# One hybrid decoder layer on one core: the down projection in seven products over two passes, small products reordered over the parts of the array, conditioning products in four column parts

## The diff under test

**Conditioning.** `m.cT` is padded with zeros to 32 columns, and product k is written to the partitions from 32 (k mod 4) on, so that four column parts of the array hold a partial sum each, over two products. The rows copied by ScalarE then cover 128 partitions, and the turning is a product with `m.fold`, a matrix of 128 by 9 that sums the four parts, instead of a transposition of nine rows.

**Small products.** In GLA the scores alternate between the two heads (that is, between the two halves of the array's rows), the four full products of a block stand together ahead of the four small ones, which alternate too, and the samples' sums have the loop over samples outside. In the samples stage the sums of lines 1489 and 1490 have the loop over key blocks outside and the samples inside.

**Down projection.** The work is cut into 24 steps (`STEPS`): two passes, each over half of the tokens of both halves (264 columns each), in a pass four pairs of output units, and for each pair three groups of hidden rows (8, 8 and 6 blocks, halves of h = 4, 4 and 3). Each step is a two by two block product done as seven products of h blocks by 264 columns each, which are summed in PSUM over the three groups. Four sums of weights and four sums of hidden rows stand for the operands of the seven products; VectorE makes both, and the hidden sums of a group are kept for the four units of a pass. VectorE joins the finished products into `m.hT` (seven additions for a pair of units), ScalarE copies the first product and squares the joined outputs, GpSimd adds the squares. A step's weights are one transfer of 1 MB (768 KB for h = 3) into two slots, in turn 4 and 5 or 0 and 1, asked for when the step before last has ended. ffn_up writes the hidden rows in another order of columns (n, h, t), so that a pass finds its halves. x2 comes back in sixteen pieces behind the weights of step 14. The tail reads and writes `m.hT` in place.

```diff
@@ ada_product, ada_turn, ada_rows @@
-        ins = pe.matmul(m.ps[0:NCOND, 7, 0:2 * P], m.cT[:, k, :], m.ring[:, 2 * pair:2 * pair + 2, k, :],
-                        start=k == 0, stop=k == KD - 1)
+        q = 32 * (k % 4)
+        ins = pe.matmul(m.ps[q:q + 32, 7, 0:2 * P], m.cT[:, k, :], m.ring[:, 2 * pair:2 * pair + 2, k, :],
+                        start=k < 4, stop=k >= KD - 4)
...
-        ins = pe.transpose(m.ps[:, 7, 256 + c * NCOND:256 + (c + 1) * NCOND], m.ada_rows[:, c * P:(c + 1) * P],
-                           m.ident[0:NCOND, 0:NCOND])
+        ins = pe.matmul(m.ps[:, 7, 256 + c * NCOND:256 + (c + 1) * NCOND], m.ada_rows[:, c * P:(c + 1) * P], m.fold[:, :],
+                        start=True, stop=True)
@@ stage_gla, TensorE @@
-                for hh in range(2):
-                    r = slice(64 * hh, 64 * hh + 64)
-                    out = ps[0:ST, 6 + hh, 0:P]
-                    for b in range(NB):
+                for b in range(NB):
+                    for hh in range(2):
+                        r = slice(64 * hh, 64 * hh + 64)
+                        out = ps[0:ST, 6 + hh, 0:P]
                         ins = pe.matmul(out, eiB[r, b * ST:(b + 1) * ST], S0[r, b, :], start=False, stop=b == NB - 1)
@@ stage_samples, TensorE @@
-                for b in range(BQ):
-                    out = ps[rows(b), 2, 0:GD]
...
+                    for j in range(KJ[br]):
+                        for b in range(BQ):
+                            pe.matmul(ps[rows(b), 2, 0:GD], PT[:, j, rows(b)],
+                                      kv[b][:, j, GD:2 * GD] if br == 1 else vw[:, b, j, :], start=j == 0, stop=False)
+                    for b in range(BQ):
+                        ins = pe.matmul(ps[rows(b), 2, 0:GD], PT[0:ST, 8, rows(b)], m.vtm[0:ST, QT, br - 1, :],
+                                        start=False, stop=True)
@@ load_down and the new class Down @@
+DOWN_ROWS = (0, FORE, KD)
+DOWN_K = (4, 4, 3)
+DOWN_SLOTS = (4, 0)
+STEPS = [(s, u, c) for s in range(2) for u in range(KD // 2) for c in range(3)]
...
+        self.a11, self.a12, self.a21, self.a22 = (w[:, 0:h, 0:P], w[:, h:2 * h, 0:P], w[:, 0:h, P:2 * P],
+                                                  w[:, h:2 * h, P:2 * P])
@@ stage_ffn_down, SP @@
+            for i in range(2, N_STEP):
+                sp.wait_ge(made, 7 * (i - 1))
+                load_down(sp, m, I, i)
+                if i == PA + 2:
+                    for k in range(KD):
+                        for h in range(2):
+                            sp.dma_start(x2(k, h), m.x2_kept[:, k, halves[h]]).then_inc(x2_in, 16)
@@ stage_ffn_down, TensorE @@
+            for i, (s, u, c) in enumerate(STEPS):
...
+                one(0, q.a11, q.b11)
+                freed(copied, n)
+                one(1, q.a12, q.b21)
+                pe.wait_ge(right, r + 3)
+                freed(joined, 7 * (n - 1) + 1)
+                one(2, q.a22, q.t4)
+                pe.wait_ge(left, 4 * i + 2)
+                freed(joined, 7 * (n - 1) + 7)
+                one(3, q.s2, q.t2)
+                one(4, q.s1, q.t1)
+                pe.wait_ge(left, 4 * i + 3)
+                pe.wait_ge(right, r + 4)
+                one(5, q.s3, q.t3)
+                pe.wait_ge(left, 4 * i + 4)
+                one(6, q.s4, q.b22)
@@ stage_ffn_down, VectorE @@
+            hidden(0)
+            weights(0)
+            hidden(1)
+            weights(1)
+            hidden(2)
+            for i, (s, u, c) in enumerate(STEPS):
+                if c == 2:
+                    join(i, True)
+                if i == PA - 2:
+                    hidden(PA)
+                if i in (PA, PA + 1):
+                    hidden(i + 1)
+                if 1 <= i < N_STEP - 1:
+                    weights(i + 1)
+                if c == 2:
+                    join(i, False)
```

264 lines of the change are left out of this document (159 added, 105 removed).

## What the kernel has to compute

```python
def block_forward(x, c, core, w_ada, b_ada, ..., w_ff_gate, w_ff_up, w_ff_down):
    mod = (c @ w_ada + b_ada)[:, None, :]                  # 9 rows, 6 * 1024 columns
    sh1, sc1, ga1, sh2, sc2, ga2 = jnp.split(mod, 6, axis=-1)
    h = rmsnorm(x, g_pre_mix) * (1 + sc1) + sh1
    z = h @ w_in                                           # queries, keys, values, gates
    ...
    o_cmp, o_slc, o_win, o_gla, states = core(q_n, kv_c, kv_s, kv_w, q_g, k_g, v_g, lg)
    ...                                                    # three softmax branches; gated linear attention (GLA)
    x = x + ga1 * rmsnorm(mix, g_post_mix)
    h = rmsnorm(x, g_pre_ffn) * (1 + sc2) + sh2
    f = (jax.nn.silu(h @ w_ff_gate) * (h @ w_ff_up)) @ w_ff_down   # 1024 -> 2816 -> 1024
    x = x + ga2 * rmsnorm(f, g_post_ffn)
    return x, states
```

## Baseline

| | |
|---|---|
| median of three runs | 2615.4 us (2615.34 to 2618.18) |
| the profiled execution | 2612.19 us |
| its span | 2610.6 us |
| TensorE busy | 2333.3 us, 89% of the span, 11508 instructions |
| VectorE, ScalarE, GpSimd busy | 743.2, 434.4, 475.9 us |
| mean granted clock of TensorE | 0.945 of full speed |

### Profiler output for the unedited kernel

One profiled execution on the slowest core, in us unless ns is written; L12 is line 12 of the kernel. 1 busy time (PEld: TensorE's weight loads), 2 busy tenths in 40 slices (PEclk: granted clock), 3 DMA queues, 4 the chain that ended last, 5 costly groups with the idle time before them and its releaser, 6 DMA issues. The chain is left out here.

```text
span 2610.6 us, 30362 instructions
## 1 busy us (share of the span) xinstructions
PE 2333.3 (89%) x11508; PEld 1725.3 (66%) x11508; DVE 743.2 (28%) x1330; ACT 434.4 (17%) x858; POOL 475.9 (18%) x447
## 2 busy tenths in 40 slices
PE   4889999567788888889999999699999999999995
PEld 3665666355644555568888866388888888666663
DVE  3221000354212466553112111733232232100005
ACT  1231000201111355531000000411111000000001
POOL 4100000100311211143211111451222212000002
PEclk8999999777599899999999999899999999999998
DMA  6432111200555100001211121031111111211111
GB/s 177 126 91 70 35 34 39 66 10 18 129 151 171 49 2 1 1 17 33 49 42 30 40 82 48 0 115 35 45 48 32 49 47 33 54 43 37 35 76 67
DMA packets 211908, 145.48 MB, mean 56 GB/s; under 512 B 33957, under 2 KB 201415, under 8 KB 211760
## 3 DMA queue, kind: packets, MB, share of 16 engines
q1 hardware_dynamic: 195680, 112.74, 15.5%
q0 software_dynamic: 7568, 29.46, 3.6%
q10 hardware_dynamic: 8576, 2.16, 0.5%
HBM read 131.79 MB, written 16.71 MB: 57 GB/s over the span
## 5 line engine op out<-in xcount | busy, mean ns | idle before, releaser
L185 PE MATMUL ps<-big,ring 128*128 128x264 f32 (+1 forms) x2992 | 784.7, 423 | 8.3 <-DVEq L2496 4.5
L185 PEld LDWEIGHTS ps<-big,ring 128*128 128x128 f32 x2992 | 570.5, 191 | 213.3 <-DVEq L2496 4.9
L185 PE MATMUL ps<-hT,ring 128*128 128x264 f32 (+1 forms) x2576 | 653.4, 413 | 21.5 <-DVEq L2659 14.8
L185 PEld LDWEIGHTS ps<-hT,ring 128*128 128x128 f32 x2576 | 492.4, 191 | 172.0 <-DVEq L2659 14.9
L2241 DVE TENSOR_TENSOR big<-big,ps 128x528 f32<-128x528 f32 x70 | 49.3, 704 | 187.6 <-PE ps L185 179.8
L209 PE MATMUL ps<-ring,conditions 128*9 128x256 f32 x384 | 96.9, 410 | 2.8 <-DMA ring<-in_w_ada 2.8
L2890 DVE COPY hT<-ps 128x352 f32 x24 | 12.6, 525 | 304.8 <-ACT big L2862 304.8
L1837 PE MATMUL ps<-ident,big 128*128 128x128 f32 x560 | 86.1, 286 | 14.2 <-ACT big L1920 11.0
L2714 POOL TENSOR_TENSOR ring<-ring 128x512 f32<-128x512 f32 x22 | 30.0, 1365 | 366.6 <-DMA ring<-in_w_ff_up 364.5
L1816 PE MATMUL ps<-big 64*128 64x512 f32 (+3 forms) x384 | 75.5, 502 | 17.2 <-ACT big L1902 13.1
L1837 PEld LDWEIGHTS ps<-ident,big 128*128 128x128 f32 x560 | 60.0, 142 | 46.1 <-issue 22.9
(11 more groups left out here) (416 smaller groups left out, 2433.3 us busy)
## 6 DMA issues: line engine op xcount, KB each, us to landing
ring<-in_w_in SPq DMA_DIRECT2D x34, 512.0 KB, 4.0
ring<-in_w_ada POOLq DMA_DIRECT2D x28, 512.0 KB, 5.6
ring<-in_w_ff_gate SPq DMA_DIRECT2D x22, 512.0 KB, 4.0
ring<-in_w_ff_up SPq DMA_DIRECT2D x22, 512.0 KB, 5.2
ring<-in_w_ada SPq DMA_DIRECT2D x20, 512.0 KB, 7.0
ring<-in_w_ff_down SPq DMA_DIRECT2D x16, 512.0 KB, 4.1
big<-in_cache_slc_kv SPq DMA_DIRECT2D x48, 128.0 KB, 3.5
x_kept<-big SPq DMA_DIRECT2D x8, 528.0 KB, 8.0
```

Of the source, the lines that this page charges most:

```text
L185: ins = pe.matmul(out, w[:, k, :], rhs(k), start=first and k == 0, stop=last and k == nk - 1)
```

## A guess before measuring

TensorE, busy 89% of the span, was taken as the bound, above all in the down projection. Terms 36.2 + 39.6 + 14.6 + 8 = 98.4 us off 2612.2, plus 3.2 to the median, gave 2517 us (range 2503 to 2547).

## On the chip

Change in run time: -3.3%.

The changed kernel takes 2528.3 us (median of four runs, 2526.39 to 2530.28) where the one before took 2616.79 beside it: ratio 0.9669, 95% interval 0.9655 to 0.9682. That is 88.5 us less; 98.4 were forecast, and 2517 us. In a second series it took 2524.28 us beside 2613.17, ratio 0.9668 (0.9651 to 0.9685), 88.9 less. The time lies in the range (2503 to 2547), 11 us above the forecast.

A forecast was written before the change was run, and what follows sets the result against it.

The forecast's parts named there:

- Down projection: Down projection: 1232 shorter instructions replace 1056, 39.9 us less; net of start and end costs 36.2 us (32 to 38.5).
- The 1.5 us: Start of the down projection: TensorE waits 1.0 to 2.6 us for VectorE's chained sums, taken as 1.5.
- the slower rival: Down projection: every step's weights come too late, 22 steps waiting 5.6 us each, 2640 us; chance 0.03.
- Conditioning products: Samples stage: four column parts run side by side, 0.9 us for 3.62; net 2.4 saved per product after longer turning.
- GLA: GLA stage: merged blocks save 0.53 us sixteen times, alternating row halves 3.06 twice; 14.6 us (9 to 18).
- Prepare: Prepare stage: shorter conditioning products count where no page wait swallows them; 8 us (3 to 10).
- Samples: Samples stage: three stretches save 19.3, 6.5 and 19.8 us, 45.6 together; net 39.6 (26 to 46).
- the term for the clock: Samples stage: shorter bursts leave two or three more stretches at half clock level, costing about 6 us.
- from there SP takes over: Samples stage from the third branch: SP's row of 32 page loads limits the saving to 6.5 of some 13 us.
- The clock rival: Samples stage: clock may stay at 1.2 GHz, 26 us more, 2543; sign: mean granted clock below about 0.8; chance 0.12.
- No overlap: Column and row parts run one after another, so only the down projection gains: 2586 us; chance 0.05.
- late feeding: Down projection: VectorE's sums, slowed beside GpSimd, cost 1 us of wait a step, 2541 us; chance 0.05.

The follow-up runs named there:

- the one of 165.2: Profile of the kernel before with only the conditioning products in four column parts, GLA taking 165.2 us; measured 2589.71 us, ratio 0.9904.
- the first idle products: Changed kernel plus unread identity-by-identity products ahead of TensorE's waits in the prepare and samples stages: 2511.4 us, ratio 0.9607.

## Review

### Why the prediction was right, and where its sizes were off

**Down projection: right, term by term.** 275.6 us were forecast (274.1 and 1.5) and 276.05 measured. The 1.5 us came out by luck and stand in another place: TensorE does not wait for the third hidden sum, because the first instructions run at half level (1.8 us more) and so cover it. VectorE's sums of 1056 elements took 1.26 us where 1.4 to 1.65 was the bound; 1 MB landed in 5.1 us where 8 was the estimate, so the slower rival had no ground. The step to the sum was 2.3 longer, as forecast (2.2). Not in the sum: the first product starts 1.4 us earlier, with 2.45 us of idle time ahead of it for 3.77, and the sum over the partitions, now behind 4.05 us of idle time, runs at half level, 3.44 us for 2.01. They cancel.

**Conditioning products: right.** 1.07 us for a forecast of 0.9, 1.93 at half level for 1.6, the turning 0.2 to 0.3 us longer at the full level. 3.62 to 1.07 is a gain of 3.4. The Trainium skill, "TensorE: Matmul & The Clock Gate", Part 3, gives 3.07 for four row tiles; an estimate by that leaves 1.2 us a product, and the trace shows less.

**GLA: right.** A block saves 0.56 us (0.53 forecast). Line 1051 saves 2.56 and not 3.06: alternating halves do not quite reach half the time. In this profile some 2 us are missing in the first pair of heads, whose first block met the half level. Over the seven profiles after and the three before (without the one of 165.2) the stage lost 14.5 us on average, for a forecast of 14.6.

**Prepare: about right, though one pair of profiles says half.** 8 us forecast and 3.8 in this pair, but 7.2 on average (198.4 us in six profiles after, 205.6 in three before). The short products of the forecast are there; the half level that the long product used to absorb falls on the work behind it in two of three turns. With idle products prepare took 189.7 to 193.7 us in three profiles.

**Samples: the shortfall, and its cause is the term for the clock.** With 35.7 us for the down projection and what follows it, the averages of prepare and GLA, and 30.7 for samples (162.9 us in two profiles before, 132.2 in three after), the terms come to 88 us, what the medians show. So nearly all of the missing 10 us are in samples, 39.6 in the sum. The products save what was forecast wherever the clock is up and nothing is waited for, as the kernel with idle products and moved conditioning products shows, stretch by stretch. Of what is missing in the changed kernel, 5.7 us lie in the first stretch, where the granted clock is 0.71 for 0.85 before; idle products alone bring 5.4 of them back, and taking out pages or weights under 1. Another 5.3 lie in the last stretch (0.84 for 0.96). There the clock and the loads are not separated: idle products alone give 0.5, the loads of weights taken out 7.4 (5.1 of it window keys), both together 6.4. "Two or three stretches ... cost about 6" was thus too few: rows at half level follow nearly every wait.

**Samples: "from there SP takes over" came out in size, 6.0 us for 6.5, but not as told.** TensorE waits for conditioning weights there, 5.4 us, and no longer for the pages, which landed just as it came. The sum had late weights only for the last product of the stage (1.0 us saved instead of 2.4). But a request goes out when a product has freed its slots, and with short products the next use comes sooner after it than a load takes to land (5.7 us in the page). Either bound alone holds this stretch at about the same length: 44.0 us without the pages, 39.7 without the weights, and then the forecast's wait for pages is 5.88 us. That the two met is luck.

**The rivals.** The clock rival named a mean below 0.8 as its point, which the prediction also listed as a sign of being wrong, and 0.79 was granted (0.74 and 0.76 in the other two profiles with these instructions). It was true in part: the time lies 11 us above the forecast where the rival put 26. TensorE's busy time in samples, 94.6 us, is 17.6 above the 77 that it reckoned for the full level, a part of it the longer turning. But its price at the end of the stage was 3 to 6 us by the first idle products, since many slow rows lie ahead of waits that end anyway, and 11.7 with the weights asked for earlier. No overlap, late feeding and late weights in the down projection are excluded by the rows above.

### What to carry to other kernels

When products are made shorter, ask when the request for their next operands goes out: a load that was hidden behind long products becomes the wait (6.1 us here for 0.2), and a transfer that seemed the bound may lie beside it. Count what a long product did for the clock: here the rows behind a wait often ran at half level, and short rows passed that level on to the work behind them. Idle products ahead of a wait are worth trying, cut to the wait, since those too many are paid in full (10 us for one row here). Before a term is called mis-sized from one pair of profiles, look at how far its stage moves between profiles with the same instructions.

### What the runs showed of the hardware

- 35 us of small products without a wait (GLA, in the kernel with the conditioning products alone) stayed at half level (granted 0.50), and so did the 128 instructions of the compress stage in every run without idle products ahead of them. Behind a row of idle products the first 64 of those ran in 7.26 us instead of 13.91; the next 64 began at the full level behind a wait of 1.55 us and fell to half (12.12), and with idle products in that wait they took 7.36. The Trainium skill, "TensorE: Matmul & The Clock Gate", section "HAM oscillation", tells of waits that send the clock down each time; these rows show it staying down without one.
- The level behind the same wait differs between executions in which the stage has the same instructions: prepare moved by 9 us and GLA by 5, and GLA by 15 once.
- Four column parts gave a factor of 3.4 for 256 columns, at both levels of the clock (3.62 to 1.07 us, 6.48 to 1.93).
